# Modulation weights by tile of h, and the first two chunks of FFN1 passed over each tile as it is made

## The diff under test

Three things change at the start of the kernel. The modulation weights are laid out by tile of h: slot t holds what makes shift and scale of tile t alone. They are multiplied in `ada_parts`: `c` is padded to 32 columns, and the eight products over k go to four groups of 32 output partitions, two to each; ScalarE copies the four partial sums out, and a small matmul with a stacked identity adds them and puts them on the partitions (`ada_sum`). x is loaded first, in four pieces, then modulation slot 0, chunk 0, slot 1, chunk 1, and slots 2 to 7. And chunks 0 and 1 of FFN1 are both passed over a tile of h as soon as it is made (`early`, `early_lo`), with the next tile's modulation between. The factor of the norm is copied from PSUM to SBUF once, the first 8 tokens (which have another `c`) are handled with each tile and no longer as a group, a third buffer (`whi_u`) takes the high part of chunk 2, and VectorE has no `ada_products` beside chunk 0; those are spread over the others.

```diff
-ADA_PE = list(range(SC1, SC1 + DT)) + list(range(SH1, SH1 + DT))
-ADA_BLOCKS = len(ADA_PE) // 4
+ADA_PE = list(range(SH1, SH1 + DT)) + list(range(SC1, SC1 + DT))
+
+PIPED, EARLY = 2, 3
 ADA_DVE = [m for m in range(MOD_TILES) if m not in ADA_PE]
 ADA_CHUNKS = len(ADA_DVE) // 2
...
-    room = up + [DT - 2] * DT + up + [DT - 2 if m <= ADA_LAST else 0 for m in range(DT)]
+    room = [0] + up[1:] + [DT - 2] * DT + up + [DT - 2 if m <= ADA_LAST else 0 for m in range(DT)]
...
-                return whi[c % HI]
-            return {PU: whi_u, PU + 1: whi[0], PK: whi[1], PK + 1: whi[0], PV: whi[1], PV + 1: whi[0]}[c]
+                return (whi + [whi_u])[c] if c < EARLY else whi[(c - EARLY) % HI]
...
             sp.dma_start(prm[:], a["prm"]).then_inc(prm_in, 16)
+            sp.dma_start(c_pad[:], a["c_pad"]).then_inc(c_pad_in, 16)
+            sp.dma_start(x_g[:], a["x_g"].rearrange("p (t n) -> p t n", t=DT)).then_inc(x_g_in, 16)
+            xs = a["x"].rearrange("p (t n) -> p t n", t=DT)
             for i in range(4):
+                sp.dma_start(x[:, 2 * i:2 * i + 2], xs[:, 2 * i:2 * i + 2]).then_inc(x_in[i], 16)
+            load_ada_pe(0)
+            load_chunk(0)
+            load_ada_pe(1)
+            load_chunk(1)
+            for i in range(2, DT):
                 load_ada_pe(i)
-            sp.dma_start(x[:], a["x"].rearrange("p (t n) -> p t n", t=DT)).then_inc(x_in, 16)
-            sp.dma_start(x_g[:], a["x_g"].rearrange("p (t n) -> p t n", t=DT)).then_inc(x_in, 16)
-            for i in range(4, 2 * ADA_BLOCKS):
-                load_ada_pe(i)
-            load_chunk(0)
-            load_chunk(1)
+            load_chunk(2)
             sp.dma_start(c_row[:], a["c"].rearrange("p (c k) -> p c k", c=NC_)).then_inc(c_in, 16)
-            load_chunk(2)
...
                 act.wait_ge(nt_ready, t + 1)
-                fn(hl[:, t, 0, GB:TOK], nt[:, t, GB:TOK], ACT.Identity, bias=mod[:, SH1 + t, 0:1]).then_inc(h_hi_ready, 1)
+                fn(hl[:, t, 0, GB:TOK], nts[t % 2][:, GB:TOK], ACT.Identity, bias=mod[:, SH1 + t, 0:1])
+                fn(hl[:, t, 0, 0:GB], nts[t % 2][:, 0:GB], ACT.Identity, bias=mod[:, SH1 + t, 1:2]).then_inc(h_hi_ready, 1)
...
-            act.wait_ge(x_in, 32)
+            act.wait_ge(x_g_in, 16)
             for m in range(DT):
+                if m % 2 == 0:
+                    act.wait_ge(x_in[m // 2], 16)
                 square(0, m)
             act.wait_ge(eps_ready, 1)
             norm_root(1, slice(0, 4))
...
-            def read_mod_rows(i):
-                act.wait_ge(mod_rows_done, i + 1)
-                copy(mod_rows[:, 512 * i:512 * (i + 1)], acc[i // 2][0:NC_, i % 2]).then_inc(mod_rows_act, 1)
-            read_mod_rows(2)
+            def read_parts(t):
+
+                act.wait_ge(part_done, t + 1)
+                if t >= 2:
+                    act.wait_ge(mod_done, t - 1)
+                copy(quads[t % 2], pn[:, t % 2, 0:2 * P]).then_inc(part_read, 1)
+
+            read_parts(0)
             split_hi(0)
-            read_mod_rows(3)
-            act.wait_ge(shift_ready, 1)
+            read_parts(1)
             hi_tile(0)
-            hi_group(0)
-            for t in range(1, DT):
+            hi_tile(1)
+            split_hi(1)
+            read_parts(2)
+            for t in range(2, DT):
+                if t < DT - 1:
+                    read_parts(t + 1)
                 hi_tile(t)
-            split_hi(1)
+            split_hi(2)
             act.wait_ge(c_in, 16)
             fn(c_row[:], c_row[:], ACT.Silu).then_inc(c_ready, 1)
...
+            both = ((slice(GB, TOK), 0), (slice(0, GB), 1))
+
+            def mod_tile(t):
+
+                dve.wait_ge(mod_done, t + 1)
+                to = mod[:, 0:2 * DT].rearrange("p (s t) c -> p s t c", s=2)[:, :, t]
+                bias = prmv("bias")[:, 0:2 * DT].rearrange("p (s t) -> p s t", s=2)[:, :, t].unsqueeze(2).broadcast_to([P, 2, NC_])
+                tt(to, pn[:, t % 2, 2 * P:2 * P + 2 * NC_].rearrange("p (s c) -> p s c", s=2), bias, ALU.add).then_inc(mod_read, 1)
+                dve.wait_ge(mod_read, t + 1)
+                st.step(v.tensor_scalar(mod[:, SC1 + t], mod[:, SC1 + t], 1.0, prmv("gain")[:, t:t + 1], ALU.add, ALU.mult))
+
             def scale_tile(t):
-                stt(out=halves(nt[:, t]), in0=halves(x[:, t]), scalar=mod[:, SC1 + t, 0:1], in1=pn[:, :, 0:HALF],
-                    op0=ALU.mult, op1=ALU.mult).then_inc(nt_ready, 1)
+                if t >= 2:
+                    dve.wait_ge(h_lo_ready, t - 1)
+                for cols, c in both:
+                    ins = stt(out=nts[t % 2][:, cols], in0=x_g[:, t] if c else x[:, t, cols], scalar=mod[:, SC1 + t, c:c + 1], in1=rstd[:, cols],
+                              op0=ALU.mult, op1=ALU.mult)
+                ins.then_inc(nt_ready, 1)
 
             def lo_tile(t):
+                dve.wait_ge(nt_ready, t + 1)
                 dve.wait_ge(h_hi_ready, t + 1)
-                stt(out=hl[:, t, 1, GB:TOK], in0=nt[:, t, GB:TOK], scalar=mod[:, SH1 + t, 0:1], in1=hl[:, t, 0, GB:TOK].bitcast(F32),
-                    op0=ALU.add, op1=ALU.subtract).then_inc(h_lo_ready, 1)
+                for cols, c in both:
+                    ins = stt(out=hl[:, t, 1, cols], in0=nts[t % 2][:, cols], scalar=mod[:, SH1 + t, c:c + 1], in1=hl[:, t, 0, cols].bitcast(F32),
+                              op0=ALU.add, op1=ALU.subtract)
+                ins.then_inc(h_lo_ready, 1)
...
-            read_mod_rows(0)
...
-            def read_mod(half, first):
-
-                dve.wait_ge(mod_pe_ready, 2 * half + 2)
-                return tt(mod[:, first:first + DT], acc[2][:, half, 0:NC_ * DT].rearrange("p (t c) -> p t c", c=NC_),
-                          prmv("bias")[:, first:first + DT].unsqueeze(2).broadcast_to([P, DT, NC_]), ALU.add)
-            st.step(read_mod(0, SC1))
-            st.step(scaled(0, SC1))
             norm_factor(1, slice(0, 4))
             dve.wait_ge(spread_ready, 1)
-            scale_group(SC1)
-            for t in range(DT):
-                scale_tile(t)
-            read_mod(1, SH1).then_inc(shift_ready, 1)
-            dve.wait_ge(shift_ready, 1)
-            shift_group(SH1)
-            lo_tile(0)
-            lo_group(0)
-            for t in range(1, DT):
-                lo_tile(t)
-
+            v.tensor_copy(rstd[:], own_b).then_inc(rstd_ready, 1)
+            dve.wait_ge(rstd_ready, 1)
...
+            for t in range(2):
+                mod_tile(t)
+                scale_tile(t)
+            for t in range(2):
+                lo_tile(t)
+            split_lo(0)
+            for t in range(2, DT):
+                mod_tile(t)
+                scale_tile(t)
+                if t > 2:
+                    lo_tile(t - 1)
+            lo_tile(DT - 1)
+
             def split_lo_first(c):
                 dve.wait_ge(hi_first, 1)
                 tt(low(c)[:, 0:SLOT // 2], buffer(c)[:, 0:SLOT // 2], high(c)[:, 0:SLOT // 2].bitcast(F32), ALU.subtract).then_inc(lo_first, 1)
-            split_lo(0)
+            for c in range(1, EARLY):
+                split_lo(c)
...
-                    split_lo(UP[j] + f + 1)
+                    if UP[j] + f + 1 >= EARLY:
+                        split_lo(UP[j] + f + 1)
...
-            def first_pair():
-
-                pe.wait_ge(hi_ready, 1)
-                for t in range(DT):
-                    for part, (tiles, group) in enumerate(((h_hi_ready, hs_hi_ready), (h_lo_ready, hs_lo_ready))):
-                        pe.wait_ge(tiles, t + 1)
-                        if t == 0:
-                            pe.wait_ge(group, 1)
+            def early(t, *chunks):
+
+                for part, made in enumerate((h_hi_ready, h_lo_ready)):
+                    pe.wait_ge(made, t + 1)
+                    for c in chunks:
+                        if part == 0 and t == 0:
+                            pe.wait_ge(hi_ready, c + 1)
                         for s in range(2):
-                            mm(bank(s), up_w(s)(whi[0], t), hl[:, t, part], start=(t == 0 and part == 0), stop=False)
-                pe.wait_ge(lo_ready, 1)
-                for s in range(2):
-                    for t in range(DT):
-                        ins = mm(bank(s), up_w(s)(low(0), t), hl[:, t, 0], start=False, stop=(t == DT - 1))
-                    ins.then_inc(acc_ready, 1)
+                            mm(bank(2 * c + s), up_w(s)(high(c), t), hl[:, t, part], start=(t == 0 and part == 0), stop=False)
+
+            def early_lo(c, *tiles):
+
+                for t in tiles:
+                    if t == 0:
+                        pe.wait_ge(lo_ready, c + 1)
+                    for s in range(2):
+                        ins = mm(bank(2 * c + s), up_w(s)(low(c), t), hl[:, t, 0], start=False, stop=(t == DT - 1))
+                        if t == DT - 1:
+                            ins.then_inc(acc_ready, 1)
 
...
-
-            def turn_mod_block(i):
```

(168 more changed lines are left out.)

## The computation

```python
def rmsnorm(x, g):
    return x * lax.rsqrt(jnp.mean(x * x, axis=-1, keepdims=True) + EPS) * g

mod = jax.nn.silu(c) @ w_ada + b_ada                 # 1024 x (9 * 1024)
sh1, sc1, g1, sh2, sc2, g2, sh3, sc3, g3 = jnp.split(mod[:, None, :], 9, axis=-1)
h = rmsnorm(x, norm_ffn1) * (1.0 + sc1) + sh1
a, b = jnp.split(h @ ffn1_w_in, 2, axis=-1)          # 1024 x (2 * 2816)
x = x + 0.5 * g1 * ((jax.nn.silu(a) * b) @ ffn1_w_out)
# then token mixing (S5 and retention), FFN2 and the final norm
```

## Where the time went without the edit

| what | value |
|---|---|
| time, median of 3 runs | 690.26 us (688.79 to 694.23) |
| the profiled execution | 688.42 us |
| its span on the slowest core | 686.6 us (the cores: 678.6 to 686.6) |
| PE busy | 641.0 us, 93% of the span |
| DVE busy | 550.0 us, 80% |
| ACT busy | 250.7 us, 37% |
| DMA | 140.03 MB, mean 204 GB/s |

### Its profile

The page is one execution under the profiler, slowest core; times in us unless marked ns, Lnnn a source line. Parts: engine busy times, 40 slices in busy tenths (PEclk is TensorE's granted clock), DMA queues, the critical chain, the costliest instruction groups (busy, mean ns, idle before and its releaser), DMA issues.

```text
span 686.6 us, 8179 instructions; the slowest of 8 cores (678.6 to 686.6 us)
## 1 busy us (share of the span) xinstructions
PE 641.0 (93%) x3068; PEld 484.5 (71%) x3068; DVE 550.0 (80%) x820; ACT 250.7 (37%) x300; POOL 188.8 (28%) x262
## 2 busy tenths in 40 slices
PE   4799999999999999999999899999995994999994
PEld 0127888888888788888888689777874972666663
DVE  0348989999689899999996665777799577998875
ACT  1346234313211131312233335451401615877662
POOL 0000003999999999990000000000000000000000
PEclk9899999999999999999999999999998897999997
DMA  8995585669455765655663221331644349999970
GB/s 248 330 333 178 187 250 177 222 208 284 152 200 217 274 233 195 241 187 194 236 217 136 85 85 62 122 124 62 215 182 138 114 130 316 323 340 341 342 259 19
DMA packets 20630, 140.03 MB, mean 204 GB/s; under 512 B 2544, under 2 KB 2800, under 8 KB 5488
## 3 DMA queue, kind: packets, MB, share of 16 engines
q1 hardware_dynamic: 20592, 139.52, 60.1%
HBM read 138.61 MB, written 0.90 MB: 203 GB/s over the span
## 4 chain that ended last, share of the span: by engine, by line
PE 68%; DVE 15%; DMA 11%; issue 3%; ACT 2%; SPq 1%; DVEq 0%; ACTq 0%
PE acc L1374 26%; PE acc L1379 13%; PE acc L1730 5%; PE acc L1532 4%; DVE pn L774 4%; DMA late<-in_ada_pe 4%; DMA late_eighth<-in_down 3%; DMA raw<-in_down 3%; PE acc L1733 2%; PE acc L1412 2%; PE pn L1730 2%; PE pn L1532 2%; DVE wlo L977 2%; DMA raw<-in_up 2%; PE acc L1477 2%
## 5 line engine op out<-in xcount | busy, mean ns | idle before, releaser
L774 DVE SCALAR_TENSOR_TENSOR pn<-ada,c_row 128x1024 f32<-128x1024 f32 x144 | 183.3, 1273 | 3.2
L1374 PE MATMUL acc<-hl,whi 128*128 128x512 f32 x672 | 164.3, 397 | 0.0
L1374 PEld LDWEIGHTS acc<-hl,whi 128*128 128x128 f32 x672 | 126.7, 189 | 30.7
L498 ACT ACTIVATE whi<-raw 128x2048 fp32r<-128x2048 f32 (+2 forms) x48 | 81.1, 1692 | 58.0 <-DMA raw<-in_down 39.4
L977 DVE TENSOR_TENSOR wlo<-raw,whi 128x2048 fp32r<-128x2048 f32 (+2 forms) x41 | 84.1, 2052 | 11.0 <-ACT whi L498 8.6
L1379 PE MATMUL acc<-hl,wlo 128*128 128x512 f32 x336 | 85.6, 397 | 0.0
L1374 PE MATMUL acc<-hid,whi 128*128 128x512 f32 x308 | 74.5, 397 | 0.8 <-ACT whi L498 0.8
L1379 PEld LDWEIGHTS acc<-hl,wlo 128*128 128x128 f32 x336 | 63.3, 188 | 15.4
L498 ACT ACTIVATE hid<-h 128x512 fp32r<-128x512 f32 x22 | 13.9, 633 | 154.1 <-DVE h L1001 154.1
L1374 PEld LDWEIGHTS acc<-hid,whi 128*128 128x128 f32 x308 | 58.0, 189 | 15.3 <-ACT whi L498 1.3
L1532 PE MATMUL acc<-whi,hl 128*128 128x512 f32 x128 | 40.7, 399 | 1.4 <-DVE prod L1111 0.6
(11 more groups left out here) (362 smaller groups left out, 1069.6 us busy)
## 6 DMA issues: line engine op xcount, KB each, us to landing
ada<-in_ada SPq DMA_DIRECT2D x36, 1024.0 KB, 6.2
raw<-in_up SPq DMA_DIRECT2D x30, 1024.0 KB, 8.5
raw<-in_down SPq DMA_DIRECT2D x16, 704.0 KB, 6.5
raw<-in_proj SPq DMA_DIRECT2D x8, 1024.0 KB, 4.9
late<-in_up SPq DMA_DIRECT2D x8, 1024.0 KB, 21.0
ada_pe<-in_ada_pe SPq DMA_DIRECT2D x4, 1024.0 KB, 12.4
late<-in_ada_pe SPq DMA_DIRECT2D x4, 1024.0 KB, 28.4
more<-in_up SPq DMA_DIRECT2D x4, 1024.0 KB, 16.7
```

Of the source, the lines that this page charges most:

```text
L498: return fn(out, in_, ACT.Copy, scale=scale)
L774: ins = stt(out=junk, in0=ada[i % 2][:, k], scalar=1.0, in1=c_row[:, c], op0=ALU.mult, op1=ALU.mult, accum_out=mod[:, ADA_DVE[2 * i + k], ...
L1374: mm(bank(n), w_of(whi[c % HI], t), rhs[:, t, part], start=(t == 0 and part == 0), stop=False)
```

## A guess before measuring

The prediction took the start's chain of load, then modulation products, as the bound. Chunk 1 ending 8.5 us earlier, less 2 to 3 us for clock, left some 6 us gained: 684 us, range 676 to 694.

## Measured

The kernel now needs 0.7% more time.

| what | before | after |
|---|---|---|
| time, median of 13 runs each | 690.21 us (687.99 to 694.23) | 695.24 us (693.15 to 697.71) |
| ratio, 95% interval | | 1.007 (1.0055 to 1.0085) |
| profiled execution, its span | 688.42, 686.6 us | 696.31, 694.2 us |
| PE busy | 641.0 us | 631.9 us |
| DVE busy | 550.0 us | 555.3 us |

The account below looks back on a forecast made before the run.

Parts of the forecast that it names:

- VectorE keeps room in FFN1, so the gain is carried.: After the start: TensorE is nearly always busy and VectorE has room, so some 6 us gained last to the end.
- Chunk 1 ends at about 66 us, 8.5 us earlier.: Start of the kernel: overlapped loads and FFN1 end chunk 1 at about 66 us, where it was 74.68 us.
- The loads: Start: 3.1 us a MiB, so x by about 11 us, slot 1 and chunk 1 by 20 and 23, slot 7 by 43.
- The slow first matmuls: First tiles: modulation about 1.3 us of TensorE a tile, two chunks' passes 1.9 us, tile 2 starting at 33 us.
- The end: End of chunk 1: tile 6 ends at 58 us, then split_lo(1) and the last passes finish at about 66 us.
- The four groups of output partitions: Modulation products at the start: the four groups were assumed to overlap, making one tile's modulation about 1.3 us of TensorE.
- The period of a tile: Start: 4.0 us of TensorE a tile, but about 5.4 us because lo_tile(t) stands behind the next tile's modulation and scaling.
- The way to the other side: Start: clock near 1.2 GHz or quadrants in sequence add 2 to 3 us a tile, about 697 us; slower by over 1%: 0.17.

## Looking back

### Why the prediction was wrong

**The main cause.** The kernel became 5.0 us slower (ratio 1.007) because one part of the change takes VectorE's five modulation products (1.3 us each) away from chunk 0 and lays them on later chunks of FFN1, where TensorE ends up waiting for them. With only these products put back beside chunk 0, and all the rest of the change kept, the kernel took 687.35 us against 687.76 for the kernel before (ratio 0.9997, 0.9981 to 1.0013). In a kernel in which VectorE's order at the start was changed as well, putting them back took the time from 690.13 to 684.87 us. Where TensorE loses the time is seen against the changed kernel with the products put back, one execution of each, means over the 8 cores:

- In the second `down` phase, five products in place of four stand ahead of the tables `lam_p`, which VectorE makes and TensorE turns. TensorE's wait for these tables is 3.5 or 3.6 us on every core in place of 2.2 (2.1 in the kernel before), and from the first to the sixth residual (VectorE's updates of x) it took 46.0 us in place of 43.8 (43.9 in the kernel before).
- TensorE came to the second `up` phase at 238.4 us in place of 237.0. On four cores it waited there 1.1 to 1.8 us for weights whose load stood in the queue behind a load for the products; with the products put back there is no such wait.
- This `up` phase then took 125.1 us in place of 123.6. On five cores TensorE waited 1.5 to 1.7 us, at 320 to 324 us, for a low part of the weights that VectorE makes; with the products put back it waited 0.4 to 0.8 us on three.

In the kernel before, with its old start, the same step cost only about 1.5 us on the cores that kept their clock (spans of 683.0 against 681.5 us in the mean). Why it costs 5 us behind the new start isn't shown.

**"VectorE keeps room in FFN1, so the gain is carried."** This is the step that made the kernel slower than before, and not only no faster. The 80% busy in the profile is a mean over the span, and the products taken from chunk 0 weren't priced at all. In FFN1 VectorE's slices stood mostly at 8 and 9 tenths, and which slot gets a product more matters: the sharing in whole numbers gave the second slot of each `down` phase five in place of four. Sharing so that both have four again put a sixth product on an `up` chunk just ahead of the first `down` phase, and there TensorE waited 1.8 to 2.6 us on four cores (ratio 1.0047). The half of the sentence on carrying was right: from the kernel with the products put back, changing VectorE's order at the start as well made chunk 2 start 2.2 us earlier and the time fall by 2.9 us.

**"Chunk 1 ends at about 66 us, 8.5 us earlier."** This is why the kernel with the products put back was level and not 6 us faster. The start gained nothing: chunk 2's first matmul came at 74.9 us in the mean of the cores, 73.7 before. Three terms of that sum were too small, on core 0:

- The loads. A MiB was priced at 3.1 us from the very start, and slot 1 was put at 20 us. It landed at 24.4, since the first stretches move less (210 GB/s from 5 to 10 us). That alone is over 4 us, and every tile stands behind it.
- The slow first matmuls. TensorE's modulation products for the first two tiles took 1.9 us each where later ones took 1.00, and the first 16 passes over h 0.46 us each with their waits, where 0.234 is usual. The passes over the third tile (tile 2) started at 39.65 us and not at 33.
- The end. VectorE makes the low part of chunk 1's weights only after the last tile, so TensorE stood still from 65.00 to 67.14 us, and then ran 8 matmuls in 2.91 us at a granted clock of 0.76.

**What held.** The four groups of output partitions do run together: eight products of 256 columns take 1.00 us, where the kernel before took 6.11 us for 7 products of 512, so 0.44 us for 256 columns and about 3.5 times as long as now. The Trainium skill, "TensorE: Matmul & The Clock Gate", Part 3 on packing small matmuls, says that products in distinct column groups run at the same time, with 2.38 times for three tiles; this trace agrees. The period of a tile was forecast at 5.4 us and is 5.54, and for the reason given, that the low part of a tile stands behind the next tile's scaling: with it right behind its own scaling the period fell to 4.48 us. The way to the other side that the prediction named, gaps that keep the clock low or groups that run one after the other, for 697 us, comes near the measured time by luck: neither happened in the steady tiles, where the granted clock was 1.00 from 35 to 60 us.

### What to carry to other kernels

Where background work is shared out over slots by a formula, a change of one slot's share moves work in all the others: list the shares before and after as whole numbers, with the places of their loads in the queue, and look at each slot in which the engine with the background work is the last to end. An engine at 80% of the span can have no room at all in the slot that counts. And a prologue rebuilt to overlap is bound by its round trip, so write out the order on each engine and ask what each item stands behind: here one call moved was worth 2.9 us, where the new prologue without it was worth nothing measurable.

### What the runs showed of the hardware that was not expected

- The first products in quadrants took twice as long as later ones (on core 0 16 records in 1.98 us at 24.4 us, 1.00 from 35 us on) while the record of the granted clock said 1.00 for that stretch. So at the start of this kernel the durations, and not the clock's row, show the rate.
- A granted clock of 0.81, from 397 us to beyond 535, on six of eight cores, in both profiled executions of one kernel (the kernel before with the products of chunk 0 spread), on two chips. The Trainium skill, "TensorE: Matmul & The Clock Gate", Part 1, tells of a peak-current limiter that holds a whole die at 13/16, 0.81, while three or more of its cores run dense matmuls. The level agrees, the extent doesn't: in these traces the cores of one die differed. In one execution cores 4 and 5 had 1.00 from 397 to 460 us while 6 and 7 had 0.81, in the other it was the reverse. And all eight cores had been busy with matmuls at 1.00 from 75 to 365 us. In every run whose lowest cores had a mean clock of 0.93 or 0.94, the low cores came in such pairs of neighbours (0 and 1, 2 and 3, 4 and 5, 6 and 7).
